# Weight slots of a decoder layer: six of 2,048 columns instead of four of 2,816, with a new dense order

## The edit

The ring has six slots of 2,048 columns. `w_down` is split into three slabs for each quarter of the output columns (8, 8 and 6 rows of 256) instead of two of 11, the compressed input projection into three slabs (208, 208 and 256 columns) instead of two of 336, and `w_uq` into two of 384. Slab k is now loaded once slab k-6 has been read for the last time; the bytes loaded stay the same. The ring of normalised activations `xn` has two buffers instead of three, which gives back what the slots take more. The dense order is written anew: norms and transposes of the next unit stand among `mA`, `mB`, `mC`; `c` stands after `dn` 8 instead of after `dn` 13; the last `dn` and the final norm of u-2 stand among the norms of the output projection. The matmuls of `c` change in shape (two accumulations of 208 columns in place of 336 and 80).

```diff
-WSLOTS = 4
-WCOLS = 11 * 256
+WSLOTS = 6
+WCOLS = 8 * 256
...
     W16 = {name: scratch("b_" + name, [rows * 128, cols]) for name, rows, cols in (
-        ("c", 2, 8 * 336), ("in", 6, 2048), ("uq", 1, 3 * 768), ("ukv", 1, 2 * 1024), ("out", 4, 2048), ("up", NJ, 2048), ("dn", 8, WCOLS))}
-    W32 = {"c": wc_d, "in": win_d, "uq": wuq_d, "ukv": wukv_d, "out": wout_d, "up": wup_d, "dn": wdn_d}
...
-        mp = y_mp(u if u else -1)
-        st = [("xload", n, 0), ("xload", n, 1)] + mp[:3] + [("dn", d, 0)] + mp[3:9] + [("dn", d, 1)] + mp[9:15]
-        st += [("dn", d, 2)] + mp[15:] + [("dn", d, 3)]
-        st += [("qn", n, 0), ("dn", d, 4), ("qn", n, 1), ("norm", n, 0), ("xload", n, 2), ("dn", d, 5), ("tr", n, 0),
-               ("norm", n, 1), ("xload", n, 3), ("dn", d, 6), ("qn", n, 2), ("tr", n, 1), ("dn", d, 7), ("qn", n, 3),
-               ("norm", n, 2), ("dn", d, 8), ("tr", n, 2), ("dn", d, 9), ("norm", n, 3), ("dn", d, 10),
-               ("tr", n, 3), ("dn", d, 11), ("dn", d, 12), ("dn", d, 13), ("qe", d, 0), ("c", n, 0), ("dn", d, 14),
-               ("en", d, 0), ("qe", d, 1), ("c", n, 1), ("ctr", n, 0), ("dn", d, 15), ("en", d, 1), ("qe", d, 2),
-               ("c", n, 2), ("ctr", n, 1), ("en", d, 2), ("qe", d, 3), ("c", n, 3), ("ctr", n, 2), ("en", d, 3)]
+        m = u if u else -1
+        st = [("xload", n, 0), ("xload", n, 1), ("mA", m, 0), ("qn", n, 0), ("dn", d, 0), ("mB", m, 0), ("mA", m, 1), ("norm", n, 0),
+              ("xload", n, 2), ("qn", n, 1), ("dn", d, 1), ("mB", m, 1), ("mC", m, 0), ("mA", m, 2), ("tr", n, 0), ("norm", n, 1),
+              ("xload", n, 3), ("qn", n, 2), ("mB", m, 2), ("mC", m, 1), ("mA", m, 3), ("dn", d, 2), ("norm", n, 2), ("mB", m, 3),
+              ("mC", m, 2), ("mA", m, 4), ("tr", n, 1), ("qn", n, 3), ("mB", m, 4), ("mC", m, 3), ("mA", m, 5), ("dn", d, 3),
+              ("norm", n, 3), ("mB", m, 5), ("mC", m, 4), ("mA", m, 6), ("tr", n, 2), ("mB", m, 6), ("mC", m, 5), ("mA", m, 7),
+              ("tr", n, 3), ("mB", m, 7), ("mC", m, 6), ("mC", m, 7), ("mstore", m, 0)]
+        st += [("dn", d, 4), ("dn", d, 5), ("dn", d, 6), ("dn", d, 7), ("dn", d, 8), ("c", n, 0), ("dn", d, 9), ("c", n, 1), ("ctr", n, 0),
+               ("dn", d, 10), ("c", n, 2), ("ctr", n, 1), ("dn", d, 11), ("c", n, 3), ("ctr", n, 2), ("krope", n, 0), ("qo", p, 0),
+               ("on", p, 0), ("ctr", n, 3), ("dn", d, 12), ("dn", d, 13), ("qe", d, 0), ("dn", d, 14), ("en", d, 0), ("qe", d, 1),
+               ("otr", p, 0), ("dn", d, 15), ("en", d, 1), ("qe", d, 2), ("qo", p, 1), ("en", d, 2), ("qe", d, 3), ("qk", n, 4),
+               ("en", d, 3), ("on", p, 1), ("qo", p, 2)]
         st += [("xl", p, i) for i in range(4)]
-        st += [("qo", p, 0), ("qk", n, 4), ("ctr", n, 3), ("on", p, 0), ("qo", p, 1), ("qk", n, 5), ("otr", p, 0),
-               ("krope", n, 0), ("on", p, 1), ("qo", p, 2), ("qk", n, 6), ("otr", p, 1), ("qk", n, 7), ("kstore", n, 0),
-               ("on", p, 2), ("qo", p, 3), ("op", p, 0), ("otr", p, 2), ("qk", n, 0), ("on", p, 3), ("op", p, 1),
-               ("otr", p, 3), ("qk", n, 1), ("op", p, 2), ("op", p, 3), ("op", p, 4), ("qk", n, 2), ("op", p, 5),
-               ("qh", p, 0), ("qk", n, 3), ("op", p, 6), ("hn", p, 0), ("qh", p, 1), ("op", p, 7), ("htr", p, 0),
-               ("hn", p, 1), ("qh", p, 2), ("v", n, 0), ("htr", p, 1), ("hn", p, 2), ("qh", p, 3), ("v", n, 1),
+        st += [("qk", n, 5), ("otr", p, 1), ("on", p, 2), ("qo", p, 3), ("qk", n, 6), ("otr", p, 2), ("on", p, 3), ("qk", n, 7),
+               ("kstore", n, 0), ("op", p, 0), ("otr", p, 3), ("op", p, 1), ("qk", n, 0), ("op", p, 2), ("op", p, 3), ("qk", n, 1),
+               ("op", p, 4), ("op", p, 5), ("qk", n, 2), ("qh", p, 0), ("op", p, 6), ("hn", p, 0), ("qh", p, 1), ("qk", n, 3),
+               ("op", p, 7), ("htr", p, 0), ("hn", p, 1), ("qh", p, 2), ("v", n, 0), ("htr", p, 1), ("hn", p, 2), ("qh", p, 3), ("v", n, 1),
                ("htr", p, 2), ("hn", p, 3), ("v", n, 2), ("htr", p, 3), ("v", n, 3), ("vstore", n, 0)]
...
-            xn_slot[(kind, u, i)] = n % 3
-            xn_before[(kind, u, i)] = xn_ring[n - 3] if n >= 3 else None
+            xn_slot[(kind, u, i)] = n % 2
+            xn_before[(kind, u, i)] = xn_ring[n - 2] if n >= 2 else None
...
-                slab(it, "c", 0, (u, "ca", 3))
-                slab(it, "c", 1, (u, "cb", 3))
+                slab(it, "ca", 0, (u, "ca", 3))
+                slab(it, "ca", 1, (u, "ca", 3))
+                slab(it, "cb", 0, (u, "cb", 3))
...
-                slab(it, "uq", 0, (u, "mq", 7))
+                slab(it, "uq", 0, (u, "mq", 6))
+                slab(it, "uq", 1, (u, "mq", 7))
                 slab(it, "ukv", 0, (u, "mkv", 7))
...
-                slab(it, "dn", i // 2, (u, "dn", i + 3))
-                slab(it, "dn", i // 2 + 1, (u, "dn", i + 3))
+                for k in range(3):
+                    slab(it, "dn", i // 4 * 3 + k, (u, "dn", i + 3))
...
-        xn = [arena.take([128, D], BF16) for _ in range(3)]
+        xn = [arena.take([128, D], BF16) for _ in range(2)]
...
-                        wd = [wv(n, 11, 256) for n in slab_no[it]]
+                        wd = [wv(n, 8 if k < 2 else 6, 256) for k, n in enumerate(slab_no[it])]
...
-                        pool.dma_start(out=wsl[nw % WSLOTS][:, 0:WC[group]], in_=W32[group][row * 128:(row + 1) * 128, :]).then_inc(l_c[nw % WSLOTS], 16)
+                        pool.dma_start(out=wsl[nw % WSLOTS][:, 0:wcols(group, row)], in_=W32[group][row * 128:(row + 1) * 128, 0:wcols(group, row)]).then_inc(l_c[nw % WSLOTS], 16)
```

More of the change, by code:

```diff
@@ L93, in build_program @@
     pos_d = din("pos", [NSEQ, 128, NB], I32)
-    wc_d = din("w_c", [2 * 128, 8 * 336], F32)
+    wca_d = din("w_ca", [2 * 128, 8 * 208], F32)
+    wcb_d = din("w_cb", [128, 8 * 256], F32)
     win_d = din("w_in", [6 * 128, 2048], F32)
-    wuq_d = din("w_uq", [128, 3 * 768], F32)
+    wuq_d = din("w_uq", [2 * 128, 3 * 384], F32)
     wukv_d = din("w_ukv", [128, 2 * 1024], F32)
@@ L99, in build_program @@
     wup_d = din("w_up", [NJ * 128, 2048], F32)
-    wdn_d = din("w_down", [8 * 128, WCOLS], F32)
+    wdn_d = din("w_down", [12 * 128, WCOLS], F32)
     gmix_d = din("g_mix", [128, D], F32)
@@ L111, in build_program, with wcols @@
     W16 = {name: scratch("b_" + name, [rows * 128, cols]) for name, rows, cols in (
-        ("c", 2, 8 * 336), ("in", 6, 2048), ("uq", 1, 3 * 768), ("ukv", 1, 2 * 1024), ("out", 4, 2048), ("up", NJ, 2048), ("dn", 8, WCOLS))}
-    W32 = {"c": wc_d, "in": win_d, "uq": wuq_d, "ukv": wukv_d, "out": wout_d, "up": wup_d, "dn": wdn_d}
-    WC = {"c": 8 * 336, "in": 2048, "uq": 3 * 768, "ukv": 2 * 1024, "out": 2048, "up": 2048, "dn": WCOLS}
+        ("ca", 2, 8 * 208), ("cb", 1, 2048), ("in", 6, 2048), ("uq", 2, 3 * 384), ("ukv", 1, 2 * 1024), ("out", 4, 2048), ("up", NJ, 2048), ("dn", 12, WCOLS))}
+    W32 = {"ca": wca_d, "cb": wcb_d, "in": win_d, "uq": wuq_d, "ukv": wukv_d, "out": wout_d, "up": wup_d, "dn": wdn_d}
+    WC = {"ca": 8 * 208, "cb": 2048, "in": 2048, "uq": 3 * 384, "ukv": 2 * 1024, "out": 2048, "up": 2048}
+    def wcols(group, row):
+        if group == "dn":
+            return 6 * 256 if row % 3 == 2 else WCOLS
+        return WC[group]
     ksb_d = scratch("k_sb", [NSEQ, 4, 128, S])
@@ L698, in tensor_program @@
                     if i == 0:
-                        w0, w1 = (wv(n, 8, 336) for n in slab_no[it])
+                        w0, w1 = (wv(n, 8, 208) for n in slab_no[it][0:2])
+                        w2 = wv(slab_no[it][2], 8, 256)
                     pa, pb_ = fill((u, "ca", i)), fill((u, "cb", i))
                     for kc in range(8):
-                        pe.matmul(pa[:, 0:336], lhsT=hT[:, kc, i * 128:(i + 1) * 128], rhs=w0[:, kc, :], start=(kc == 0), stop=(kc == 7))
+                        pe.matmul(pa[:, 0:208], lhsT=hT[:, kc, i * 128:(i + 1) * 128], rhs=w0[:, kc, :], start=(kc == 0), stop=(kc == 7))
                     for kc in range(8):
-                        ins = pe.matmul(pa[:, 336:416], lhsT=hT[:, kc, i * 128:(i + 1) * 128], rhs=w1[:, kc, 0:80], start=(kc == 0), stop=(kc == 7))
+                        ins = pe.matmul(pa[:, 208:416], lhsT=hT[:, kc, i * 128:(i + 1) * 128], rhs=w1[:, kc, :], start=(kc == 0), stop=(kc == 7))
                     ins.then_inc(full[at[(u, "ca", i)][0]])
                     for kc in range(8):
-                        ins = pe.matmul(pb_[:, 0:256], lhsT=hT[:, kc, i * 128:(i + 1) * 128], rhs=w1[:, kc, 80:336], start=(kc == 0), stop=(kc == 7))
+                        ins = pe.matmul(pb_[:, 0:256], lhsT=hT[:, kc, i * 128:(i + 1) * 128], rhs=w2[:, kc, :], start=(kc == 0), stop=(kc == 7))
                     ins.then_inc(full[at[(u, "cb", i)][0]])
@@ L736, in tensor_program @@
                     if i == 0:
-                        wq, wkv = wv(slab_no[it][0], 3, 768), wv(slab_no[it][1], 2, 1024)
+                        wq, wkv = [wv(n, 3, 384) for n in slab_no[it][0:2]], wv(slab_no[it][2], 2, 1024)
```

(16 more changed lines are left out.)

## What the kernel has to compute

```python
p = rmsnorm(x, g_mix) @ w_in                     # 1024 -> 2208
q_sb, k_sb, v_sb, c_q, c_kv, k_rope = split(p)   # 512 512 512 384 256 32
# 8 heads of 64, strictly causal stick-breaking attention
z = q_sb @ k_sb.T * 64 ** -0.5
log_keep = where(visible, log_sigmoid(-z), 0)
a = where(visible, exp(log_sigmoid(z) + reverse_cumsum(log_keep) - log_keep), 0)
o_sb = a @ v_sb
# 8 heads of multi-head latent attention
q = rmsnorm(c_q, g_cq) @ w_uq                    # 384 -> 8 * (64 + 32)
k_nope, v = split(rmsnorm(c_kv, g_ckv) @ w_ukv)  # 256 -> 8 * (64 + 64)
o_mla = causal_softmax((q_nope @ k_nope.T + rope(q_rope) @ rope(k_rope).T) * 96 ** -0.5) @ v
x = x + concat(rmsnorm(o_sb), rmsnorm(o_mla)) @ w_out
u = causal_depthwise_conv3(rmsnorm(x, g_ffn) @ w_up)   # 1024 -> 2 * 2816
x = x + (silu(gate) * val) @ w_down                    # 2816 -> 1024
out = rmsnorm(x, g_final)
```

## The kernel as it stood

| | value |
|---|---|
| time, median of 3 runs | 2848.22 us (2844.91 to 2864.11) |
| time of the profiled execution | 2835.45 us |
| span of its slowest core | 2833.9 us (cores: 2805.8 to 2833.9) |
| granted clock of TensorE by core | 0.933 to 0.940 of full |
| PE (matmul) busy | 2284.2 us (81%) |
| ACT (ScalarE) busy | 1851.1 us (65%) |
| DVE (VectorE) busy | 1519.6 us (54%) |
| POOL (GpSimd) busy | 306.3 us (11%) |
| chain that ended last | PE 54%, DVE 12%, issue 11%, ACT 10%, DMA 9% |
| w_up, first use: load / store of a slab | 8.2 / 9.6 us to landing |
| w_up, w_in, w_out, later uses: load of 512 KB | 4.0 to 4.9 us to landing |
| w_down, later uses: load of 704 KB | 5.1 us to landing |

### Its profile

The page is one execution under the profiler, slowest core; times in us unless marked ns, Lnnn a source line. Parts: engine busy times, 40 slices in busy tenths (PEclk is TensorE's granted clock), DMA queues, the critical chain, the costliest instruction groups (busy, mean ns, idle before and its releaser), DMA issues.

```text
span 2833.9 us, 64382 instructions; the slowest of 8 cores (2805.8 to 2833.9 us)
## 1 busy us (share of the span) xinstructions
PE 2284.2 (81%) x17568; PEld 1396.4 (49%) x17568; DVE 1519.6 (54%) x3230; ACT 1851.1 (65%) x4368; POOL 306.3 (11%) x355
## 2 busy tenths in 40 slices
PE   4475678868799888898888787989889887898786
PEld 3243344346454565544653464546554454556435
DVE  4323335653567645576448634675557534574573
ACT  2356665566777888786645667677767888783432
POOL 1000002210002100021002100120002100021020
PEclk9697798989999999999999999999999998999898
DMA  7522237947434323342544343444434232243442
GB/s 164 169 65 88 64 92 163 205 114 175 140 116 146 116 89 114 104 133 91 173 142 125 99 136 122 145 136 127 131 109 135 75 111 100 79 128 108 148 128 88
DMA packets 120692, 346.71 MB, mean 122 GB/s; under 512 B 11936, under 2 KB 44448, under 8 KB 120352
## 3 DMA queue, kind: packets, MB, share of 16 engines
q1 hardware_dynamic: 114016, 317.55, 35.3%
q0 software_dynamic: 6336, 25.04, 5.5%
HBM read 306.82 MB, written 60.75 MB: 130 GB/s over the span
## 4 chain that ended last, share of the span: by engine, by line
PE 54%; DVE 12%; issue 11%; ACT 10%; DMA 9%; POOL 2%; ACTq 1%; DVEq 1%; SPq 1%; POOLq 0%
PE pb L778 12%; PE pb L788 11%; PE pb L767 4%; PE pb L723 4%; PE pb L663 3%; PE pb L616 3%; DVE arena L1213 3%; PE pb L631 3%; DVE arena L1214 2%; PE pb L634 2%; POOL arena L1283 2%; PE pb L683 2%; DVE arena L996 2%; DMA b_up<-arena 2%; ACT arena L856 2%
## 5 line engine op out<-in xcount | busy, mean ns | idle before, releaser
L778 PE MATMUL pb<-arena 128*128 128x512 bf16 x2816 | 672.8, 383 | 39.3 <-DVE arena L1214 36.3
L962 ACT ACTIVATE arena<-pb,arena 128x512 f32<-128x512 f32 x352 | 275.6, 783 | 234.9 <-POOL arena L1283 223.8
L778 PEld LDWEIGHTS pb<-arena 128*128 128x128 bf16 x2816 | 258.8, 98 | 342.5 <-issue 81.7
L996 DVE TENSOR_TENSOR arena<-arena 128x512 bf16<-128x512 bf16 (+8 forms) x1298 | 340.6, 281 | 155.0 <-PE pb L634 49.5
L846 ACT ACTIVATE arena<-pb 128x512 bf16<-128x512 f32 (+3 forms) x640 | 346.2, 541 | 88.0 <-PE pb L647 82.4
L837 ACT ACTIVATE arena<-pb 128x512 f32<-128x512 f32 (+3 forms) x640 | 344.6, 538 | 80.3 <-PE pb L619 49.1
L865 ACT ACTIVATE arena<-pb 128x512 bf16<-128x512 f32 (+3 forms) x640 | 315.6, 547 | 117.0 <-PE pb L666 58.1
L856 ACT ACTIVATE arena<-arena 128x512 bf16<-128x512 f32 (+3 forms) x640 | 369.0, 577 | 23.7 <-DVE arena L996 20.7
L788 PE MATMUL pb<-arena 128*128 128x256 bf16 x2816 | 342.0, 282 | 48.6 <-POOL arena L1283 28.7
L1283 POOL TENSOR_TENSOR arena<-arena 128x512 bf16<-128x512 f32 x176 | 223.6, 1270 | 1449.4 <-DVE arena L1222 1449.2
L1213 DVE SCALAR_TENSOR_TENSOR arena<-pb,arena 128x511 f32<-128x511 f32 x352 | 263.0, 747 | 185.3 <-ACT arena L966 156.1
(11 more groups left out here) (97 smaller groups left out, 2785.2 us busy)
## 6 DMA issues: line engine op xcount, KB each, us to landing
arena<-b_up SPq DMA_DIRECT2D x154, 512.0 KB, 4.0
arena<-b_dn SPq DMA_DIRECT2D x56, 704.0 KB, 5.1
arena<-x SPq DMA_DIRECT2D x60, 512.0 KB, 6.0
arena<-b_in SPq DMA_DIRECT2D x42, 512.0 KB, 4.9
out<-arena SPq DMA_DIRECT2D x32, 512.0 KB, 3.0
arena<-b_out SPq DMA_DIRECT2D x28, 512.0 KB, 4.8
arena<-w_up POOLq DMA_DIRECT2D x22, 512.0 KB, 8.2
b_up<-arena SPq DMA_DIRECT2D x22, 512.0 KB, 9.6
```

Of the source, the lines that this page charges most:

```text
L778: ins = pe.matmul(p[:], lhsT=wu[:, kc, part * 128:(part + 1) * 128], rhs=hF[:, kc, :], start=(kc == 0), stop=(kc == 7))
L996: return dve.tensor_tensor(out=out, in0=a, in1=b_, op=op)
```

## A guess before measuring

No engine was taken as full: PE busy 81%, the chain of waits running through matmuls, ScalarE, VectorE and PE hand-offs, and 9% transfers. Gains less added waits summed to about 35 to 40 us less, near 2810 us, range 2755 to 2862.

## Measured

Change in run time: +0.86%.

The changed kernel is slower: the ratio of its time to that of the kernel before is 1.0086 (95% interval 1.0067 to 1.0105), about 24 us at 2,845 us. It took 2867.84 to 2887.40 us in the 8 of 16 runs in which no half of the chip ran at a clearly lower clock; only such runs of any kernel are compared in this document. Its profiled execution spans 2867.4 us (cores 2852.1 to 2867.4) against 2833.9, at a granted clock of 0.924 to 0.930.

What follows compares the result with a forecast made beforehand.

Steps and rivals of the forecast that it cites:

- the slots: Six slots for four: 30 to 45 us from output and value projection slab waits, 15 to 20 us from w_up's first pass.
- mixing the norms of the next unit into the latent up-projections: Latent up-projections: spreading them among norms shortens PE's waits for VectorE to clear their banks, some 5 to 10 us gained.
- new slab waits: PE waits 3 to 4 us at c, 1 to 3 us each at dn 4 and dn 12; 25 to 35 us over five units.
- the lost buffer: Third xn buffer goes, tying VectorE more closely to PE's transposes: 5 us lost.
- bad case: Strongest way to the other side, about 2885 us; slower by over 1% had a chance of 0.14.
- three conditions: New slab waits hit fully in every unit, VectorE's blocked norms delay attention, first pass stays bound by transfers: about 2885 us.
- first pass through w_up: Load, use and store cycle per slot, stage 165 us; deeper with six slots, 139 us of transfers remain, 15 to 20 back.
- The waits for the second half of w_out and for the value projection: Slabs whose slots were read just before cost PE about 3.7 us each a unit; removing them gains 30 to 45 us.

## Review

### Why the prediction was wrong

The forecast was 2810 us (2755 to 2862), faster by over 1%; measured was 0.86% slower, at 2868 to 2887 us, an outcome within 1% that it had given a chance of 0.28. Its sum gave back 45 to 65 us for the slots and 5 to 10 us for mixing the norms of the next unit into the latent up-projections, and took off 30 to 40 us for new slab waits and the lost buffer. These terms leave 10 to 45 us, in the middle about 27; the 35 to 40 us that it named is the upper part of that. Measured apart, the slots gave back 66 us (0.9768 of the time before), and the new order with four slots cost 68 us (1.0238).

**The main cause: VectorE meets the norms of the next unit ahead of the copy that frees a bank for PE.** The new order puts the squares, norms and transposes of the next unit among the latent up-projections: `mA`, the matmuls on PE, `mB`, by which ScalarE and VectorE empty their result banks, and `mC`, the transposes on PE. The next `mA` can start only when `mB` has emptied its key and value bank, and the last step of `mB` is a VectorE copy. VectorE goes through its list in order, as its timeline shows. It is taken from the changed kernel in the stage of unit 6 (start us, us, engine line op): L998 empties a transpose, L1086 is a norm, L1011 the square of another block, the six L1008 of 64 columns the rotation in `mB`, L1154 the copy.

```profile
1930.22 0.69 DVE L998 COPY arena<-pb 128x1024 bf16<-128x1024 bf16 x1 [1.66 <-PE pb L705]
1930.83 1.28 DVE L1086 SCALAR_TENSOR_TENSOR arena<-arena 128x1024 bf16<-128x1024 f32 x1
1932.02 0.51 DVE L1008 TENSOR_TENSOR arena<-arena 128x512 bf16<-128x512 bf16 x1
1932.46 1.21 DVE L1011 SCALAR_TENSOR_TENSOR arena<-arena 128x1024 bf16<-128x1024 f32 x1
1933.60 0.07 DVE L1011 DVE_READ_ACCUMULATOR arena<-arena 128x1 f32 x1
1933.60 1.27 DVE L1008 TENSOR_TENSOR arena<-arena 128x64 f32<-128x64 f32 x6
1934.79 0.42 DVE L1154 CAST arena<-pb 128x256 bf16<-128x256 f32 x1
```

PE's timeline of the same stretch and a little beyond; the brackets give the idle time ahead and what ended it, and L800 is a block of w_down:

```profile
1927.83 0.65 PE L754 MATMUL pb<-arena 128*128 128x384 bf16 x3 [0.38 <-DVE arena L1154]
...
1935.46 0.65 PE L754 MATMUL pb<-arena 128*128 128x384 bf16 x3 [3.85 <-DVE arena L1154]
...
1938.88 3.04 PE L800 MATMUL pb<-arena 128*128 128x256 bf16 x22
...
1954.64 3.69 PE L800 MATMUL pb<-arena 128*128 128x256 bf16 x22
```

The copy starts at 1934.79, with VectorE busy without a gap since 1930.22; the norm and the square ahead of it are 1.28 + 1.21 us. PE, which had both attention and w_down behind this `mA`, stood still for 3.85 us. The Trainium skill's page "TensorE: Matmul & The Clock Gate" gives the queues of ScalarE and VectorE as strict first in, first out in its opening table; the trace agrees, the copy never passing the norm ahead of it. The same work with `mB` ahead, in the kernel that moves only that:

```profile
1886.06 1.29 DVE L1008 TENSOR_TENSOR arena<-arena 128x64 f32<-128x64 f32 x6 [1.02 <-ACT arena L930]
1887.27 0.42 DVE L1154 CAST arena<-pb 128x256 bf16<-128x256 f32 x1
1887.61 0.68 DVE L998 COPY arena<-pb 128x1024 bf16<-128x1024 bf16 x1
1888.20 0.41 DVE L1008 TENSOR_TENSOR arena<-arena 128x512 bf16<-128x512 bf16 x1
1888.54 1.28 DVE L1086 SCALAR_TENSOR_TENSOR arena<-arena 128x1024 bf16<-128x1024 f32 x1
1889.73 1.22 DVE L1011 SCALAR_TENSOR_TENSOR arena<-arena 128x1024 bf16<-128x1024 f32 x1
```

Over the whole run the change raised PE's wait at `mA` from 25.9 to 55.5 us and at `mC`, for ScalarE's part of `mB`, from 3.3 to 27.0 us. Moving the norms back, with all else of the change kept, took the ratio from 1.0086 to 0.9855; leaving them in place and moving only `mB` ahead of them took the time to 2815 to 2821 us (0.991) beside 2836 to 2845 us of the kernel before, with 10.8 and 4.1 us of those waits left. That is the cause, shown by both: moving `mB` alone gave back about 1.8 points, some 50 us, of the 2.3 points, some 65 us, that moving the norms gave back. The second figure holds a shorter wait of `c` for its slabs too (14.5 to 3.1 us).

**The failed step: "spreading the latent up-projections among norms should shorten PE's waits ... 5 to 10 us".** The forecast gives no working for it. Seen from PE, more items between two `mA` leave VectorE more time; in VectorE's own list the new items stand ahead of the release that PE waits for, and that the step left out. The term came out at 50 to 65 us with the other sign. Only in the stage of unit 1, which has no w_down blocks, does the mixed order gain: 195 us against 203 us with the norms moved back. The forecast's bad case, 2885 us, lies near what was measured, but by luck: of its three conditions only one, a first pass through w_up that stays bound by transfers, came true. It had VectorE's norms blocked; what the runs show is norms that ran and held up the copy behind them.

**Idle time also costs clock.** Between mA 0 and mA 7 of unit 6 the granted clock of the changed kernel was 0.88, and right behind it, in the rest of w_down and `c`, 1.00. The same stretch of the kernel before had 0.91 over 39 us, so part of the dip was there already. Over the whole stage it is 0.95 against 0.98. The windows are the two stretches and the whole stage after, then the whole stage before; the numbers behind the length are the busy us of PE, its weight loads, VectorE, ScalarE and GpSimd, then the granted clock:

```profile
1908.00:1967.00 59.00, 42.91 (x329) 27.09 (x328) 35.38 (x104) 39.86 (x99) 8.16 (x14) 0.88 0.21 65
1967.00:2031.00 64.00, 53.92 (x499) 40.16 (x498) 21.05 (x57) 43.47 (x110) 1.98 (x4) 1.00 0.35 104
...
1905.00:2123.00 218.00, 175.17 (x1454) 118.34 (x1451) 109.82 (x273) 154.05 (x375) 10.21 (x19) 0.95 0.35 109
```

```profile
1888.00:2090.00 202.00, 168.36 (x1451) 114.22 (x1448) 111.85 (x276) 155.88 (x379) 8.68 (x19) 0.98 0.37 116
```

Behind the wait of 3.85 us the 22 matmuls of the next w_down block took 3.04 us, and behind one of 2.60 us at 1952.20 they took 3.69 us, against 2.56 us at 1921.87. The Trainium skill's page "TensorE: Matmul & The Clock Gate", under "Part 1: The HAM clock gate (the "warmup" mystery)", has the array at 1.2 GHz when idle and at 2.4 GHz when busy; 3.69 against 2.56 us agrees with a part of that block at the lower level. With equal matmuls, PE is busy for 2308.7 us in the changed kernel and 2263.6 us with the six slots and the old order: 45 us of the 102 us between their spans (2867.4 and 2765.6 us).

**The slots: size right, place in part wrong.** Forecast were 45 to 65 us for six slots in place of four; six slots with the old order took 0.9768 of the time before, 66 us less. The waits for the second half of w_out and for the value projection (18.4 and 13.4 us) went, as forecast. But 15 to 20 us were booked on the first pass through w_up, which took 148 us before and 147 after, with the DMA engines busy for 0.83 and 0.88 of it. The forecast's 165 us for that stage ran on into the next one, up to the first w_down block; between the value projection and the last w_up matmul it was 148. That the size came right all the same is luck: the slots gained in the stages of stick-breaking attention instead, 216 to 204 us for unit 1, 229 to 208 for unit 2, and 35 us in units 3 to 6 together. With the six slots and the old order PE waits 5.6 us for weight slabs in the whole run, against 67.7 us before. In unit 1 its wait for w_out at the first use (7.6 us) went, in unit 2 that for w_down at the first use fell from 12.5 to 4.4 us; no term of the forecast stood for these. Part of the gain is less time at the lower clock (PE busy 2284.2 to 2263.6 us).

**The new slab waits: right at `c`, too dear at w_down.** Forecast were 3 to 4 us at `c` in five units and 1 to 3 us at two w_down blocks, 25 to 35 us in all; PE waited 14.5 us in four units for the slabs of `c`, 3.6 us each, and only 3.8 us for w_down, 18.3 us in all.

**The lost xn buffer: too dear.** 5 us were forecast; with the third buffer given back the ratio was 1.0108 (1.0071 to 1.0146) against 1.0086, so no cost of the buffer can be seen.

**What stays open.** Moving `mB` alone left 0.991, a little above the 0.9855 of moving the norms, and has only two runs. With the norms moved back the kernel still takes 0.9855 against 0.9768 with the whole old order, about 25 us, and the intervals (0.9797 to 0.9914, 0.9730 to 0.9806) just touch. What the rest of the new order costs there, `c` close behind w_down (3.1 us of PE's waits) or the final norms among those of the output projection, was not taken apart.

### What to carry to other kernels

When independent work is woven into a pipeline to fill one engine, read the list of every engine that it touches: an item of 1.2 us that stands ahead of a bank release on an in-order engine holds up the engine that waits for the bank, and all that stands behind on that one. Put the release first and the filler behind it. And when one change holds two ideas, time each alone: here a gain of 2.3% lay hidden under a loss of 2.4%.

### What was unexpected in the hardware

Of the 102 us between the changed kernel and the one with its slots alone, 45 us are the same 17,568 matmuls being busy for longer. In the stage of unit 6, where PE waited 7 times for VectorE at `mA`, 11.5 us in all and at most 3.9, the mean granted clock of the 59 us around them was 0.88, against 0.91 in the same stretch of the kernel before, where PE waited there 6 times, 3.7 us in all. Over that stage PE was busy for 175.2 us instead of 168.4 us: of the 16 us by which the stage grew, 7 are longer matmuls.
